# Two transformer layers in fp32: every RMS norm and the GEMMs beside it handled in two parts of the tokens

## The chip, the cores and the metric

One core of a Trainium2 chip runs the whole inference step in one launch. The metric is the device time in microseconds (us) of that core, as the median over several executions; less is better. The engines are PE (TensorE: matrix products; PEld is its weight load), DVE (VectorE), ACT (ScalarE), POOL (GpSimd) and SP (SyncE, which here only issues transfers). The engines run side by side, each through its own list of instructions in the order written, and meet through semaphores.

## The reference, cut to what matters

Two layers (`DEPTH` 2) over 128 context tokens and 512 latent tokens, width 1024. `mixers` stands for four groups of heads (neighbourhood attention A, pooling B, latent attention C, windowed attention D), whose outputs lie side by side in 1024 columns.

```python
def rms_norm(x, g):
    xf = x.astype(jnp.float32)
    xf = xf * lax.rsqrt(jnp.mean(xf * xf, axis=-1, keepdims=True) + EPS)
    return (xf * g.astype(jnp.float32)).astype(x.dtype)

def layer(x, mod, p):                     # mod: six vectors of adaln(cond, w_ada, b_ada)
    sh1, sc1, g1, sh2, sc2, g2 = mod      # one set for the context, one for the latents
    h = rms_norm(x, p['norm1']) * (1 + sc1) + sh1
    mixed = mixers(h @ p['w_in'])         # 1024 -> ten projections -> attention, pooling
    x = x + g1 * (mixed @ p['w_out'])     # 1024 x 1024
    h = rms_norm(x, p['norm2']) * (1 + sc2) + sh2
    z = jax.nn.relu(h @ p['mlp_w1'])      # 1024 x 4096
    return x + g2 * ((z * z) @ p['mlp_w2'])   # 4096 x 1024
```

`adaln` is `silu(cond) @ w_ada + b_ada`, 1024 x 6144 for each layer.

## The kernel before

**Layout.** The residual stream is kept transposed, `xT`: 128 partitions, 8 chunks (`KC`) of 128 channels, 640 tokens (`NTOK`, the context's 128 first). Every fp32 matrix product is made of three products in the faster fp32r type: each operand is split into a rounded half (`_hi`) and the rest (`_lo`), and hi by hi, hi by lo and lo by hi are summed. In the output projection and the MLP, one product over 640 tokens is two matmuls of 320 columns (`HALF`) in two PSUM banks, so `three` issues six matmuls for each weight tile.

**Weights.** They come in units of 1 MB, two buffers, in one order (`weight_units`): per layer nine units of input projections (`cq`, `ckv`, `up`, `naq`, ...), four of the output projection (`wo`, numbers U+9 to U+12, 256 output columns each), then for eight groups (`GROUPS`) of 512 hidden columns two `w1` and two `w2` units (U+13 to U+44). SP's queue loads each, ScalarE rounds it (`split_hi`, recorded at L786), VectorE subtracts (`split_lo`, L1119), each at a hand-written place in the engine's list.

**Products for adaLN.** They are cut into "ticks": some 8 matmuls each on TensorE (L1517), for every fourth a copy of a row on ScalarE, a transposition on TensorE (L1506) and a sum and a product on VectorE (L1130, L1132). They stand at hand-written places as fillers: ticks of the next layer's first part in the gap of layer 0's MLP norm, the "late" ticks of the layer (16 on, 18 of them, `late_ticks`) from its input norm on through its projections, and the last ones (20) in the attention over A and D, where layer 0 puts all 20 (`in_attention`) and layer 1 puts 17 with three behind the sums of its MLP norm.

**A norm.** ScalarE squares chunk after chunk (L820) as soon as the chunk of `xT` is final; VectorE adds the squares up; TensorE sums over the partitions with a matrix of ones (`sums`, L1535, four matmuls); VectorE forms mean plus eps (L1150); ScalarE takes the root, behind a load of its function table (L824, L827); VectorE inverts (L1153). Then, for each of the eight chunks: chunks 0, 1, 4 and 6 are scaled on VectorE (L1178, context and latents apart, 128 and 512 columns) and shifted and rounded on ScalarE (L838), the others are multiplied on GpSimd (L734), scaled and shifted (L843) and rounded (L786) on ScalarE. For each VectorE gives the rest `h_lo` (L1167, L1170). The GEMM behind the norm waits for `h_lo` chunk by chunk:

```python
for k in range(KC):
    if (g, j, cc) == (0, 0, 0):
        pe.wait_ge(h_lo_ready, (2 * l + 1) * KC + k + 1)
    last = three(out, (w[0][:, k, c:c + P], w[1][:, k, c:c + P]), (h_hi[:, k, :], h_lo[:, k, :]), k == 0, k == KC - 1)
```

**The GEMMs beside a norm.** The output projection takes the 8 output chunks `d` in order, all 8 chunks of its input each (`w_out`, L1491); `first_w_out` starts chunk 0 while the last pairs of attention are under way. VectorE gates each result and adds it to `xT` (`add_gated`, L1318: three pieces of 128, 192 and 320 columns), and the square of that chunk can follow. The accumulators alternate between two pairs of banks, so the third chunk waits until the first is gated. The MLP's last group ends with the eight chunks of `w2`, gated in the same way; behind them comes the next layer's input norm and the projection `cq` (`project`, L1563: five tiles of 128 tokens, 24 matmuls of 256 columns each, with the weights as the moving operand), then `ckv`. Behind the second of these, TensorE transposes their results (L1471); later, `up` takes 384 and 512 columns.

The order of all of this on every engine is written out by hand; the code of each engine's loop holds the same sequence.

## Time and profile before

| | |
|---|---|
| median of 3 runs | 1806.52 us (1806.32 to 1810.6) |
| profiled execution | span 1815.3 us; no other time of its own is recorded |
| TensorE matmuls | 1651.7 us busy, 91% of the span |
| TensorE weight loads | 1519.3 us, 84% (beside the matmuls) |
| VectorE | 900.2 us, 50% |
| ScalarE | 648.6 us, 36% |
| GpSimd | 168.5 us, 9% |
| HBM | 88 GB/s over the span |

The span is that of one execution under the profiler, from its first to its last instruction. A busy time adds up an engine's instructions. In the rows below, "idle before" is the time for which an engine stood still ahead of an instruction, and "<-" names what ended it. PEclk is the share of full speed that TensorE's clock was granted. Tensor names stand as out<-in; `ps` is PSUM; L numbers are lines of the kernel (helpers have one line for all their callers).

### The profile page before, as it was taken

The page shows a single profiled execution, that of the slowest core. Times are in us where ns is not written, and L with a number is a line of the kernel's source. Part 1 is how long each engine was busy: PE and PEld are TensorE (multiplying, and loading weights), DVE is VectorE, ACT ScalarE, POOL GpSimd, SP SyncE. Part 2 cuts the span into 40 slices and gives each one's busy share as a digit, 9 for nine tenths or more (in the row PEclk, how much of TensorE's full clock was granted, in tenths as well). Part 3 has the DMA queues.
Part 4 walks back from the last instruction along what each step waited for, and adds up shares of the span by engine and source line. Part 5 has one row for each costly group of instructions (what it writes and reads, how often), then busy time and mean ns, then how long its engine had stood idle before and what let it go on. Part 6 is the DMA issues. An engine that isn't in the chain of part 4 may idle for free.

```text
span 1815.3 us, 28091 instructions
## 1 busy us (share of the span) xinstructions
PE 1651.7 (91%) x11686; PEld 1519.3 (84%) x11686; DVE 900.2 (50%) x1358; ACT 648.6 (36%) x995; POOL 168.5 (9%) x123
## 2 busy tenths in 40 slices
PE   5778897989899999999968798978969999999998
PEld 3755795679799999999958568956969999999998
DVE  3553336744744544444574533486364444444543
ACT  4444543642522122222143554356243122222221
POOL 1002202520100000000010030053010000000000
PEclk8787998999999999999988899989979999999999
DMA  9440343316222222222244004341202222232221
GB/s 311 142 141 1 63 136 94 117 40 203 83 70 70 71 93 71 70 70 72 84 133 141 24 1 106 103 147 56 70 24 90 74 71 70 71 93 70 70 70 58
DMA packets 150598, 160.91 MB, mean 89 GB/s; under 512 B 16134, under 2 KB 132552, under 8 KB 150472
## 3 DMA queue, kind: packets, MB, share of 16 engines
q1 hardware_dynamic: 149768, 158.92, 28.5%
q8 instruction: 92, 1.51, 0.4%
q14 instruction: 34, 0.28, 0.0%
q10 hardware_dynamic: 576, 0.16, 0.0%
q0 software_dynamic: 128, 0.05, 0.0%
HBM read 154.20 MB, written 4.65 MB: 88 GB/s over the span
## 4 chain that ended last, share of the span: by engine, by line
PE 76%; DVE 12%; ACT 7%; issue 2%; POOL 1%; DMA 1%; ACTq 0%; DVEq 0%; SPq 0%; POOLq 0%
PE ps L1491 56%; PE ps L1563 11%; PE ps L1604 4%; PE ps L1616 2%; PE ps L1638 1%; DVE hf L1178 1%; PE ps L1471 1%; POOL pr_a L742 1%; ACT pt_c L786 1%; DVE rstd L1153 1%; DVE extrema L1259 1%; DVE extrema L1276 1%; PE ps L1517 1%; DVE mod L1132 1%; ACT w_hi L786 1%
## 5 line engine op out<-in xcount | busy, mean ns | idle before, releaser
L1491 PE MATMUL ps<-h_hi,w_hi 128*128 128x320 f32 x1280 | 296.1, 313 | 16.7 <-DVE h_lo L1170 13.0
L1318 DVE SCALAR_TENSOR_TENSOR xT<-ps,mod,xT 128x128 f32<-128x128 f32 (+2 forms) x432 | 190.0, 440 | 237.3 <-PE ps L1491 225.9
L786 ACT ACTIVATE w_hi<-w_raw 128x2048 fp32r<-128x2048 f32 (+1 forms) x90 | 171.1, 1901 | 366.8 <-PE ps L1491 357.5
L1491 PE MATMUL ps<-h_lo,w_hi 128*128 128x320 f32 x1280 | 294.1, 311 | 0.0
L1491 PE MATMUL ps<-h_hi,w_lo 128*128 128x320 f32 x1280 | 294.0, 311 | 0.0
L1119 DVE TENSOR_TENSOR w_lo<-w_raw,w_hi 128x2048 fp32r<-128x2048 f32 (+1 forms) x90 | 204.7, 2274 | 138.0 <-ACT w_hi L786 136.9
L1491 PE MATMUL ps<-z_hi,w_hi 128*128 128x320 f32 x1024 | 233.7, 309 | 0.9 <-DVE xT L1318 0.9
L1491 PE MATMUL ps<-z_lo,w_hi 128*128 128x320 f32 x1024 | 233.1, 309 | 0.0
L1491 PE MATMUL ps<-z_hi,w_lo 128*128 128x320 f32 x1024 | 233.1, 309 | 0.0
L1491 PEld LDWEIGHTS ps<-h_hi,w_hi 128*128 128x128 f32 x1280 | 215.9, 190 | 20.2 <-issue 13.0
L1491 PEld LDWEIGHTS ps<-h_lo,w_hi 128*128 128x128 f32 x1280 | 216.7, 190 | 0.0
L1491 PEld LDWEIGHTS ps<-h_hi,w_lo 128*128 128x128 f32 x1280 | 216.0, 190 | 0.0
L1563 PE MATMUL ps<-w_hi,h_hi 128*128 128x256 f32 x560 | 166.3, 297 | 25.2 <-DVE h_lo L1170 12.2
L1416 DVE TENSOR_TENSOR z_sq<-z_relu 128x640 f32<-128x640 f32 x64 | 52.8, 825 | 249.2 <-ACT z_relu L1091 249.1
L1491 PEld LDWEIGHTS ps<-z_hi,w_hi 128*128 128x128 f32 x1024 | 170.8, 188 | 1.2 <-DVE xT L1318 1.2
L1491 PEld LDWEIGHTS ps<-z_lo,w_hi 128*128 128x128 f32 x1024 | 171.1, 188 | 0.0
L1491 PEld LDWEIGHTS ps<-z_hi,w_lo 128*128 128x128 f32 x1024 | 171.0, 188 | 0.0
L1563 PE MATMUL ps<-w_hi,h_lo 128*128 128x256 f32 x560 | 161.9, 289 | 0.0
L1563 PE MATMUL ps<-w_lo,h_hi 128*128 128x256 f32 x560 | 161.8, 289 | 0.0
L1091 ACT ACTIVATE z_relu<-ps 128x640 f32<-128x640 f32 x64 | 45.2, 707 | 306.8 <-PE ps L1491 306.8
L1563 PEld LDWEIGHTS ps<-w_hi,h_hi 128*128 128x128 f32 x560 | 110.5, 197 | 32.9 <-issue 11.1
L1563 PEld LDWEIGHTS ps<-w_hi,h_lo 128*128 128x128 f32 x560 | 111.1, 198 | 0.0
(220 smaller groups left out, 1943.0 us busy)
## 6 DMA issues: line engine op xcount, KB each, us to landing
w_raw<-in_mlp_w SPq DMA_DIRECT2D x64, 1024.0 KB, 5.3
ada_own<-in_w_ada SPq DMA_DIRECT2D x53, 512.0 KB, 4.6
w_raw<-in_w_in SPq DMA_DIRECT2D x16, 1024.0 KB, 6.3
ada_mix<-in_w_ada SPq DMA_DIRECT2D x21, 512.0 KB, 7.2
ada_room<-in_w_ada SPq DMA_DIRECT2D x16, 512.0 KB, 8.8
w_raw<-in_w_out SPq DMA_DIRECT2D x8, 1024.0 KB, 7.1
ada_first<-in_w_ada SPq DMA_DIRECT2D x6, 512.0 KB, 9.0
x_in<-in_x_sample SPq DMA_DIRECT2D x1, 2048.0 KB, 8.6
```

What stands on the lines that cost most here:

```text
L742: do(pool.tensor_tensor(v, v, rinv[:, i % 2, :].unsqueeze(2).broadcast_to(list(v.shape)), ALU.mult), p_normed)
L786: do(nc.scalar.activation(out, in_, ACT.Copy), sem)
L1091: do(nc.scalar.activation(z_relu[:, c % 2, :].rearrange("p (a n) -> p a n", a=2), acc_view(i), ACT.Relu), m_act)
L1119: do(V.tensor_tensor(w_lo[:, n % 2, 0:w], w_raw[:, n % 2, 0:w], f32(w_hi[:, n % 2, 0:w]), ALU.subtract), w_lo_ready)
L1132: do(V.tensor_tensor(m, m, vcol[:, l, R_ADA + c:R_ADA + c + 4].unsqueeze(2).broadcast_to([P, 4, 2]), ALU.add))
L1153: do(V.reciprocal(rstd[:, :], rstd[:, :]), rstd_ready)
L1318: do(V.scalar_tensor_tensor(dst, src, gate[:, m:m + 1], dst, ALU.mult, ALU.add), sem if last else None)
L1416: do(V.tensor_tensor(z_sq[:, c % 2, :], z_relu[:, c % 2, :], z_relu[:, c % 2, :], ALU.mult), z_sq_ready)
L1491: ins = M.matmul(out[:, a_, :], lhs, rhs[:, HALF * a_:HALF * a_ + HALF], start=first and n == 0, stop=last and n == 2)
L1563: last = M.matmul(bank(i % 2)[:, 0:cols], x[p][:, k, :], w[r][:, k, :], start=k == 0 and q == 0, stop=k == kk - 1 and q == 2)
L1604: last = M.matmul(dst, lhs, rhs, start=True, stop=True, skip_group_check=True)
L1616: last = M.transpose(ps[:, c:c + P], probs(i, pair)[:, h, P * j:P * j + P], ident[:, :])
```

## The change

The tokens are handled in two parts around each norm: part 0 is tokens 256 to 639, part 1 tokens 0 to 255 (which hold the context).

- Squares, sums, mean, root, reciprocal and the eight chunks of the norm are made for part 0 and then for part 1, on all engines (`square_x`, `sums`, `mean`, `invert`, `scale_x`, `h_halves`, `h_of` take a part). The load of the root's table stands in part 0 only.
- The output projection becomes two rounds over chunks of its input rows: round 0 takes input chunks 2 to 5 for all 8 output chunks and all tokens, round 1 takes 0, 1, 6 and 7, for part 0 of all 8 output chunks, then for part 1. Each round's result is gated and added to `xT`. Two output chunks of round 0 stand inside the end of attention (`first_w_out`). The weight units are now 512 rows by 512 columns. The sums of part 0 stand behind three chunks of part 1 (`SUM_AFTER`).
- The MLP's first group takes its first hidden chunk for part 0, then the sums of part 1, the other three chunks for part 0, and the four for part 1. The last group's `w2` goes over part 0 and then part 1, with the next layer's sums of part 0 behind three chunks of part 1. The next `cq` takes the three tiles of part 0 first; the sums of part 1 stand within its first tile.
- Accumulators of a part take one bank each; matmuls over a part have 384 or 256 columns.
- In layer 0's MLP norm the next layer's ticks stand two behind each chunk of part 1, the last two behind the sums of part 1. Layer 1's late ticks take layer 0's places (none in the input norm), and its attention takes all 20 of the last ones. The first two units of the output projection are split in the attention (there was one).

The core of the diff (renamed keys, index helpers and the signatures are left out, and so is `square_z`, which is the old code moved into a function):

```diff
+PARTS = ((256, NTOK), (0, 256))
+PART_SEGMENTS = (((1, 256, NTOK),), ((0, 0, CTX), (1, CTX, 256)))
+SPLIT_TILES = (2, 3, 4, 0, 1)
+WO_K = ((2, 3, 4, 5), (0, 1, 6, 7))
...
-        out += [(l, "wo", j) for j in range(D // UW)]
+        out += [(l, "wo", r, j) for r in range(2) for j in range(2)]
...
+SUM_AFTER = 3
...
+            proj += [(l, n, t) for t in (SPLIT_TILES if n in ("cq", "ckv") else range(NT + (n == "ukv")))]
...
-        acc += [(l, "wo", d, "dve") for d in range(KC)] + [(l, "sum2", "dve")]
-        acc += [(l, "z", g, c, "act") for g in range(GROUPS) for c in range(GC)]
+        acc += [(l, "wo", 0, None, d, "dve") for d in range(KC)] + [(l, "wo", 1, 0, d, "dve") for d in range(KC)]
+        acc += [(l, "wo", 1, 1, d, "dve") for d in range(SUM_AFTER)] + [(l, "sum2", 0, "dve")]
+        acc += [(l, "wo", 1, 1, d, "dve") for d in range(SUM_AFTER, KC)]
+        acc += [(l, "z", 0, 0, 0, "act"), (l, "sum2", 1, "dve")] + [(l, "z", 0, 0, c, "act") for c in range(1, GC)]
+        acc += [(l, "z", 0, 1, c, "act") for c in range(GC)]
+        acc += [(l, "z", g, None, c, "act") for g in range(1, GROUPS) for c in range(GC)]
...
+            elif s[1] == "sum2":
+                return (7,)
+            else:
+                p, c = s[3], s[4]
+                if p is not None:
+                    return ((len(PARTS) * c + 2 * p) % 4 if s[1] == "wo" else c % 4,)
...
+        IN_ATTENTION = 20
...
-            cuts = ((0, 0, 4, 9, 14, 18), (0, 8, 8, 12, 15, 18))[min(l, 1)]
+            cuts = (0, 0, 4, 9, 14, 18)
...
+                    r, cols = u[2], slice(512 * u[3], 512 * u[3] + 512)
+                    dst = dst.rearrange("p (k c) -> p k c", k=GC)
+                    for k, of, rows in ((0, 256, 512),) if r == 0 else ((0, 0, 256), (2, 768, 256)):
+                        sp.dma_start(dst[:, k:k + rows // P, :],
+                                     a["w_out"][l, of:of + rows, cols].rearrange("(k p) c -> p k c", p=P))\
+                          .then_inc(w_dma[n % 2], 16)
...
+                if part == 0:
+                    do(nc.scalar.activation(warm[:, :], ones[:, 0:1], ACT.Sqrt))
                 l, name = nrm // 2, ("sum1", "sum2")[nrm % 2]
-                act.wait_ge(m_dve, acc_ix.last_reader(acc_ix.at[(l, name)])[1])
-                do(nc.scalar.activation(rstd[:, :], rstd[:, :], ACT.Sqrt), sqrt_ready)
...
                 split_hi(U + 9)
+                split_hi(U + 10)
...
+                split_hi(U + 11)
+                split_hi(U + 12)
+                def gated(part, d):
+                    act.wait_ge(m_dve, acc_ix.last_reader(acc_ix.at[(l, "wo", 1, part, d)])[1])
+                    square_x(nrm, part, d)
+                for d in range(KC):
+                    gated(0, d)
+                for d in range(KC):
+                    gated(1, d)
+                    if d == SUM_AFTER:
+                        root_x(nrm, 0)
+                    if more:
+                        ada_ticks(48 * (l + 1), range(2 * d, 2 * d + 2))
+                    if d == 4:
+                        split_hi(U + 13)
+                    if d > 4:
+                        h_halves(nrm, 0, (d - 5,))
+                h_halves(nrm, 0, range(3, KC))
+                split_hi(U + 14)
+                if more:
+                    ada_ticks(48 * (l + 1), range(16, 18))
+                root_x(nrm, 1)
+                h_halves(nrm, 1)
...
+                        if d == SUM_AFTER:
+                            root_x(nrm, 0)
+                            split_hi(U + 45)
+                        if d > SUM_AFTER:
+                            h_halves(nrm, 0, (d - SUM_AFTER - 1,))
+                    h_halves(nrm, 0, range(KC - SUM_AFTER - 1, KC))
+                    root_x(nrm, 1)
...
+                        split_lo(45 * l + 8 + j)
...
+                def gated(r, part, d):
+                    i = acc_ix.at[(l, "wo", r, part, d)]
+                    dve.wait_ge(m_done, i + 1)
+                    add_gated(d, part, mod[:, l % 2, GATE1 + d, :], acc_view(i), m_dve)
+                for d in range(KC):
+                    gated(0, None, d)
+                    if d in (3, 7):
+                        split_lo(U + 11 + d // 4)
+                for d in range(KC):
+                    if d:
+                        add_square(nrm, 0, d - 1)
+                    gated(1, 0, d)
+                def more_gated(d):
+                    if d:
+                        add_square(nrm, 1, d - 1)
+                    gated(1, 1, d)
+                    if more:
+                        ada_ticks(48 * (l + 1), range(2 * d, 2 * d + 2))
+                for d in range(SUM_AFTER):
+                    more_gated(d)
+                mean(nrm, 0)
+                more_gated(SUM_AFTER)
+                invert(nrm, 0)
+                more_gated(4)
+                split_lo(U + 13)
+                h_of(nrm, 0, {c: lambda d=c + 5: more_gated(d) for c in range(3)})
+                split_lo(U + 14)
+                if more:
+                    ada_ticks(48 * (l + 1), range(16, 18))
+                mean(nrm, 1)
+                invert(nrm, 1)
+                h_of(nrm, 1)
...
+                if more:
+                    mean(nrm, 0)
+                    more_summed(SUM_AFTER)
+                    invert(nrm, 0)
+                    scales(nrm)
+                    split_lo(U + 45)
+                    h_of(nrm, 0, {c: lambda d=c + SUM_AFTER + 1: more_summed(d) for c in range(KC - SUM_AFTER - 1)})
+                    mean(nrm, 1)
+                    invert(nrm, 1)
+                    h_of(nrm, 1)
...
+                project(l, U, "cq", SPLIT_TILES, 2 * l, {4: lambda: sums(l, "sum1", 1)} if l else {})
...
+                def first_w_out(d):
+                    pe.wait_ge(mix_lo, pair_at[(l, "C", 3, 1)] + 1)
+                    pe.wait_ge(exp_done, signals(pair_at[(l, "D", 3, d)]))
+                    w_out(0, None, d)
+                attention(l, "AD", {2: lambda: wait_read(acc_ix, acc_ix.at[(l, "mix", 1)], m_act, m_dve),
+                                    20: lambda: first_w_out(0), 21: lambda: first_w_out(1)})
+                for d in range(2, KC):
+                    w_out(0, None, d)
+                pe.wait_ge(mix_lo, did["pair"])
+                for d in range(KC):
+                    w_out(1, 0, d)
+                pe.wait_ge(ada_reduced, 12 * (l + 1))
+                more = l + 1 < DEPTH
+                for d in range(KC):
+                    if d == SUM_AFTER:
+                        sums(l, "sum2", 0)
+                    w_out(1, 1, d)
+                    if more:
+                        ada_ticks(48 * (l + 1), range(2 * d, 2 * d + 2))
...
+                z_part(0, 0)
+                sums(l, "sum2", 1)
+                if more:
+                    ada_ticks(48 * (l + 1), range(16, 18))
+                for c in range(1, GC):
+                    z_part(0, c)
+                for c in range(GC):
+                    z_part(1, c)
...
+                w2(U + 43, g, 0, range(4))
+                w2(U + 44, g, 0, range(4, KC))
+                for d in range(KC):
+                    if more and d == SUM_AFTER:
+                        sums(l + 1, "sum1", 0)
+                    w2(U + 43 + d // 4, g, 1, (d,))
```

## Rows read from the trace of the kernel before

**Rows 1.** Chain of work that ended last: start us, us, what

```profile
130.81 5.77 PE ps L1563 x48
...
386.61 5.47 PE ps L1491 x36
...
398.21 51.29 PE ps L1491 x348
...
488.30 425.98 PE ps L1491 x2904
...
1018.40 5.77 PE ps L1563 x48
...
1267.74 5.48 PE ps L1491 x36
...
1355.94 428.05 PE ps L1491 x2904
```

**Rows 2.** Timeline of VectorE, layer 1's MLP norm: start us, us, instruction, idle before

```profile
1330.73 1.39 DVE L1318 SCALAR_TENSOR_TENSOR xT<-ps,mod,xT 128x128 f32<-128x128 f32 x3 [3.90 <-PE ps L1491]
1334.45 0.82 DVE L1150 TENSOR_SCALAR rstd<-ps 128x640 f32<-128x640 f32 x1 [2.33 <-PE ps L1535]
1336.20 4.15 DVE L1153 RECIPROCAL rstd<-rstd 128x640 f32<-128x640 f32 x1 [0.93 <-ACT rstd L827]
...
1342.30 3.47 DVE L1178 SCALAR_TENSOR_TENSOR hf<-xT,acol,rstd 128x128 f32<-128x128 f32 x4
...
1358.21 0.83 DVE L1167 TENSOR_TENSOR h_lo<-hf,h_hi 128x640 fp32r<-128x640 f32 x1 [0.29 <-ACT h_hi L786]
```

**Rows 3.** Windows behind layer 1's projection: busy of PE, PEld, DVE, ACT, POOL; PEclk, DMA

```profile
1330.50:1347.20 16.70, 4.20 (x29) 2.04 (x28) 12.62 (x15) 5.92 (x10) 3.08 (x2) 0.77 0.00 0
1347.20:1362.00 14.80, 13.17 (x53) 12.40 (x54) 12.97 (x15) 12.60 (x18) 3.31 (x2) 0.57 0.00 1
```

**Rows 4.** Timeline of TensorE: the end of the second projection, layer 0 and 1

```profile
92.84 0.38 PE L1471 MATMUL ps<-ident,cq_st 128*128 128x128 f32 x2
...
984.28 0.29 PE L1563 MATMUL ps<-w_lo,h_hi 128*128 128x256 f32 x1
984.40 0.82 PE L1471 MATMUL ps<-ident,cq_st 128*128 128x128 f32 x6
```

**Rows 5.** Waits of TensorE: what waited for what, us in total, times, longest us

```profile
PE ps L1491 <- DVE h_lo L1170: 13.0, 3, 9.8
```

**Rows 6.** Groups by form: busy us, mean ns of one | idle before

```profile
L1119 DVE TENSOR_TENSOR w_lo<-w_raw,w_hi 128x2048 fp32r<-128x2048 f32 x88 | 201.7, 2292 | 109.8 <-ACT w_hi L786 108.6
...
L786 ACT ACTIVATE w_hi<-w_raw 128x2048 fp32r<-128x2048 f32 x88 | 168.6, 1916 | 366.7 <-PE ps L1491 357.5 <-DMA out_na_k_new<-st 4.5 <-DMA w_raw<-in_w_in 1.3
...
L1318 DVE SCALAR_TENSOR_TENSOR xT<-ps,mod,xT 128x320 f32<-128x320 f32 x144 | 79.3, 551 | 5.1
...
L1318 DVE SCALAR_TENSOR_TENSOR xT<-ps,mod,xT 128x128 f32<-128x128 f32 x144 | 50.5, 351 | 227.2 <-PE ps L1491 225.9
...
L843 ACT ACTIVATE hf<-hf,mod,acol 128x128 f32<-128x128 f32 x16 | 7.9, 493 | 0.5
...
L824 ACT ACT_TABLE_LOAD x3 | 3.8, 1283 | 0.1
```

**Rows 7.** Timeline of GpSimd, the same stretch

```profile
1340.50 3.16 POOL L734 TENSOR_TENSOR hf<-xT,rstd 128x640 f32<-128x640 f32 x2 [68.65 <-DVE rstd L1153]
```

**Rows 8.** Timeline of TensorE: last scores over D in attention, layer 0 and 1

```profile
350.07 1.57 PE L1604 MATMUL ps<-d_k,d_q 128*128 128x256 f32 x8
...
1235.56 1.58 PE L1604 MATMUL ps<-d_k,d_q 128*128 128x256 f32 x8
```

**Rows 9.** Timeline of TensorE: matmuls of 384 columns

```profile
997.99 0.34 PE L1563 MATMUL ps<-w_hi,cqT_lo 128*128 128x384 f32 x1
...
1000.82 0.34 PE L1563 MATMUL ps<-w_lo,cqT_hi 128*128 128x384 f32 x1
```

**Rows 10.** DMA issues of the page: KB each, us to landing

```profile
w_raw<-in_w_out SPq DMA_DIRECT2D x8, 1024.0 KB, 7.1
```

More of the change, by code:

```diff
@@ L386, in dma_count @@
         def dma_count(n):
-            return 16 * (n // 2 + 1 + sum(units[m][1] == "up" for m in range(n % 2, n + 1, 2)))
+            return 16 * sum(2 if units[m][1] == "up" or units[m][1:3] == ("wo", 1) else 1 for m in range(n % 2, n + 1, 2))
         def wait_unit_done(eng, n):
@@ L986, in unit @@
                         split_hi(U + n + 1)
-                    for t in range(first, tiles):
+                    order = SPLIT_TILES if name in ("cq", "ckv") else range(first, tiles)
+                    for t in order:
+                        if name == "cq" and t in (2, 3):
+                            h_halves(2 * l, 1, range(4 * t - 8, 4 * t - 4))
                         evacuate(l, name, t, dst(t), cols)
-                        if t == 1 and root_of:
+                        if root_of and t == order[1]:
                             root(l, root_of)
@@ new lines, in more_summed @@
+                def more_summed(d):
+                    if d and more:
+                        add_square(nrm, 1, d - 1)
+                    summed(GROUPS - 1, 1, d)
+                for d in range(SUM_AFTER if more else KC):
+                    more_summed(d)
+                if more:
+                    mean(nrm, 0)
+                    more_summed(SUM_AFTER)
+                    invert(nrm, 0)
+                    scales(nrm)
+                    split_lo(U + 45)
[3 more added lines that the diff above has]
+                    h_of(nrm, 1)
@@ new lines, in z_part @@
+                    out = begin_acc((l, "z", 0, part, c))
+                    s, e = PARTS[part]
+                    cols = slice(P * (c % 2), P * (c % 2) + P)
+                    for k in range(KC):
+                        if c == 0:
+                            pe.wait_ge(h_lo_ready, KC * nth(2 * l + 1, part) + k + 1)
+                        last = three_part(out, (w[0][:, k, cols], w[1][:, k, cols]), (h_hi[:, k, s:e], h_lo[:, k, s:e]),
+                                          k == 0, k == KC - 1)
@@ new lines, in _ @@
+                for n in range(15, 43):
+                    u = units[U + n]
+                    g, j = u[2], u[3]
+                    if u[1] == "w2":
+                        w2(U + n, g, None, range(4 * j, 4 * j + 4))
+                        continue
+                    s = (U + n) % 2
+                    pe.wait_ge(w_lo_ready, U + n + 1)
+                    w = [x[:, s, :].rearrange("p (k c) -> p k c", k=KC) for x in (w_hi, w_lo)]
+                    for cc in range(2):
+                        out = begin_acc((l, "z", g, None, 2 * j + cc))
+                        c = P * cc
+                        for k in range(KC):
+                            last = three(out, (w[0][:, k, c:c + P], w[1][:, k, c:c + P]),
+                                         (h_hi[:, k, :], h_lo[:, k, :]), k == 0, k == KC - 1)
+                        last.then_inc(m_done, 1)
@@ L1829, in _ @@
+                g = GROUPS - 1
+                w2(U + 43, g, 0, range(4))
+                w2(U + 44, g, 0, range(4, KC))
+                for d in range(KC):
+                    if more and d == SUM_AFTER:
+                        sums(l + 1, "sum1", 0)
+                    w2(U + 43 + d // 4, g, 1, (d,))
+                    if not more and d:
+                        turn_result(d - 1)
             turn_result(KC - 1)
```

484 lines of the change are left out of this document (254 added, 230 removed).

## The prediction

> **What bounds the kernel now.** I read the page's shares first, then TensorE's waits, then the chain that ended last, then the timelines of each engine around the four norms. TensorE is busy 91% of the span. The reader is to see in the chain that it is bound by columns in the long GEMMs: 2904 matmuls of 320 columns take 425.98 us, 0.1467 us each [rows 1]. Nothing is to be had there; what can be had is the time around the norms.
>
> Take the norm ahead of layer 1's MLP. The last output-projection matmul leaves TensorE at 1330.5 (the gating behind it starts at 1330.73 [rows 2]). The run of 2904 matmuls from 1355.94 ends at 1783.99 [rows 1], and 24 matmuls ran ahead of it; at 0.1467 us they would have had to start at 1354.5. So the norm costs 24.0 us. The windows show it: TensorE busy 4.20 of 16.7 us, in the sums and in three ada ticks (products of the conditioning, put there to fill; I put one at 0.55 us, an estimate: a third of what the sums leave of the 4.2), then a stretch at a mean granted clock of 0.57, so mostly at 1.2 GHz and not 2.4 [rows 3]. Some 20 us are lost. The same count for layer 0's MLP norm, with 96 matmuls ahead of the run from 488.30 and the projection's end at 449.50, gives 24.7 us [rows 1], with 17 ticks in it, some 9 us at that price. For layer 1's input norm: the two projections behind it end at 984.40 [rows 4], 240 matmuls of 256 columns, 0.120 us from one to the next, before that is 955.6, and the last GEMM ended at about 924.8 (72 of its 3072 matmuls are left behind the run's end at 914.28 [rows 1]): 31 us, with 8 ticks in it. The wait that ends last is for h_lo, from VectorE [rows 5].
>
> Inside such a norm the order is: gating, square, sums, mean, root, reciprocal (4.15 us), then eight chunks of scale, round and subtract. First chunk 13 us after the sums, last chunk at 1359.04, 25 us after them [rows 2].
>
> **What the change does to that chain.** TensorE gets the work of the second 256 tokens (part 1) to do while the first 384 (part 0) are normalised. Part 1 of the output projection is 96 matmuls of 256 columns, 11.5 us. The chain, though, runs on VectorE and ScalarE, and they get more to do inside it. I walk it for layer 1's MLP norm, W being the end of part 0 of the second round. Durations scale from the rows: a gating piece costs 0.218 us plus 1.04 ns per column (551 ns at 320, 351 at 128 [rows 6]), and a square or copy on ScalarE about as 0.2 plus 0.84 ns per column.
>
> W itself comes 1.1 us late: the split of the last unit (2.29 us on VectorE [rows 6]) is queued between the gating of round 0's last chunk and the first of round 1, and the third chunk of round 1 waits for the bank that this gating frees. And the first chunk of part 1 uses the bank of the last of part 0: 1.0 us for its gating.
>
> Then, in us from W: three chunks of part 1 end at 5.3, the sums at 6.8, the mean at 7.6. The root is issued only behind the fourth chunk's square (9.8), and the table load (1.28 us [rows 6]), which lay beside the sums before, is on the path; root done 11.9. Reciprocal of 384 columns, 2.55 us: 14.5. VectorE then adds and gates chunk 4 (15.8), waits until ScalarE has squared it and rounded the next weights (1.92 us [rows 6]), subtracts them (2.29 us): 20.6. Only now come the first scales, each with a gating of chunks 5, 6 and 7 (1.2 us each with its add) before it. First h_lo at 26.4, last at 33.4. TensorE meanwhile is held by the two banks that the gatings free (chunk 6 waits for chunk 4's gating, chunk 7 for chunk 5's) and stands idle for most of 13 us. So the first GEMM matmul comes 26.4 - 6.8 = 20 us after its sums, against 13 before; the 7 us of cover are spent on what was put into the chain.
>
> The second chain is longer than its cover too. The split of the next weights again stands ahead of the mean (ScalarE 1.9, VectorE 2.3, to 37), mean, root and reciprocal of 256 columns take 2.8 (to 40), and the eight chunks of part 1 take 11.4, because ScalarE has 20 short instructions there, 9.4 us with their gaps (two pieces of 128 where before there was a 128 and a 512; 128 columns cost 0.49 us [rows 6]). ScalarE reads the GEMM's first bank only behind them, at 51.4; TensorE, done with part 0 at about 47.5, waits 4 us, and starts at 1.2 GHz again (1.6 us). 96 matmuls of 256 columns end it at W + 64.5, up to 65.9.
>
> Where the GpSimd multiplies run beside VectorE, before's trace has two scales of 128 + 512 columns at 3.47 us, where the gating's form would give 2.2 [rows 2, 6], beside two GpSimd multiplies of 3.16 us together [rows 7]. Whether gating is held up in the same way no row shows. Free is the lower end, used above; held up, each MLP norm costs 1.4 us more; I take 0.7, as both operations are nearest of kind. The Trainium skill (SBUF — State Buffer, "Who interferes with whom") says that a VectorE instruction with two SBUF inputs contends with GpSimd's reads, and one with at most one does not. By it the scales contend, as the trace shows, and the gating, which reads one operand in PSUM, would not: the sum would be 1.4 us lower.
>
> **The sum.** From the end of round 0 (R): after, R + 18.0 + 65.2 = R + 83.2; before, 28.15 for the rest of the projection, 24.0, and 28.15 for the first two weight units, R + 80.3. **Layer 1's MLP norm: +2.9.** The same walk in layer 0 has the ticks between the chunks (two behind each, about 1.0 us), a copy of the ticks' row on ScalarE behind the root, and three ticks whose results VectorE reduces inside the chain: last h_lo at W + 39.5, end at W + 71, R + 89.0 against R + 81.0. **+8.0.** Bounds for each: 6 lower if the chain's pieces overlap better than the order lets me see, 4 higher if TensorE stays at 1.2 GHz through the stalls.
>
> **Layer 1's input norm.** Cover is part 1 of the last MLP group, 11.5 us. No table load here; reciprocal done 12.2 after part 0's end, but the split of the next weights (2.29 us, beside GpSimd) and four gatings stand in the chain: first h_lo at 21, last at 29. In the projection, the fourth and fifth tile wait for banks that ScalarE empties only behind four and eight chunks of part 1: the projection ends at 50 to 51.5, that is at 963.3 to 965, against 970.0 (984.4 [rows 4] less 14.4 for the next 120 matmuls). **-6.**
>
> **Ticks moved.** Eight ticks of layer 1 leave that norm for the stages behind it, as in layer 0. Their price is in the trace, since layer 0 has them there: from the transposes behind the second projection to the run of 48, layer 0 takes 130.81 - 92.84 = 37.97, layer 1 takes 1018.40 - 984.40 = 34.0 [rows 1, 4], and four ticks between the two projections are 1.9. **+5.9** (0 if layer 0 is slow for another reason). Three ticks move into layer 1's last attention: from its first scores to the first projection matmul behind its products layer 0 takes 36.54 us (350.07 to 386.61), layer 1 32.18 (1235.56 to 1267.74) [rows 1, 8]. **+4.4** (0.5 each, so +1.5, at least).
>
> **Small terms.** The tail of attention: behind its 36 matmuls the projection stands until 398.21 for 6.1 us [rows 1], about 4.3 of them, by estimate, transposes and products; the first round reads only pooled and C chunks and needs no wait there: of the 1.8 left I take 1.2 in each layer, **-2.4**. One more weight split early in attention, where VectorE has slack for all but 0.6: **+1.2**. The start: squares in 16 pieces come 2.4 us later, the ticks' reductions no longer run beside GpSimd and give as much back, and by the same walk the first projection ends 2.5 us earlier to 2 later: **-1.5**. The last gating is two pieces, not three: **-0.65**. Width: a 384-column matmul takes 0.177 us ((1000.82 - 997.99) / 16 [rows 9]), with 0.120 that is 0.0036 more than two of 320; 288 pairs in each layer, 0.35 of it per layer already in W: **+1.4**. Weight loads change in shape only (w_out 2 KB runs instead of 1 KB) and are issued before they are due; cover gone, one costs its landing, 7.1 us [rows 10].
>
> Sum: +2.9 + 8.0 - 6 + 5.9 + 4.4 - 2.4 + 1.2 - 1.5 - 0.65 + 1.4 = +13. I shade it to +12 because I twice chose the later of two starts. The profiled execution would go from its span of 1815.3 to 1827. That span lies 8.8 us above the median of the timed runs; the difference carried to 1806.5 gives 1818, slower by 0.65%.
>
> **The rivals.**
> *The cover works.* If VectorE's first h_lo comes at about W + 19 and not 26, because the splits and three gatings fit into its waits, the norms of MLP 0, MLP 1 and the input of layer 1 each lose 7 us more: +12 - 21 = -9, 1797. It decides as soon as the first h_lo comes 5 us earlier than I have it (+12 - 15 = -3). For it: VectorE is busy only 50% of the span. Against: in the stretch that counts it follows one written order, and each item has a producer on ScalarE or TensorE.
> *The ticks cost nothing.* If layer 1's shorter stages had another cause, 10.3 falls away: +2, 1808. Against: the three ticks' rows stand in the gap's place.
> *The clock.* Each MLP norm has four stalls of 3 us and more where before had two or three. If TensorE stays at 1.2 GHz for all work between them, then some 15 us of work between the stalls of each takes up to twice as long; a third of that is 5 us for each norm: +22, 1828.
>
> **How the numbers follow.** Mine 0.48, the clock 0.12, ticks free 0.22, cover 0.18. Differences within 0.3% (5.4 us) can't be told from none. My case has its own spread of about 8 us, so a fifth of it lands within the band, and as much of the ticks' case lands above it: slower 0.60, same 0.22, faster 0.18. The range from 1799 to 1832 leaves out most of the cover case and little else; the likeliest one's own range is 1810 to 1827.
>
> **What would show it.** In the profile after: the first h_lo of part 0 20 us or more behind its sums in layer 1's MLP norm; stalls of TensorE inside part 1 of the projection, released by gating; a gap of about 4 us ahead of part 1 of the first MLP group; layer 1's attention as long as layer 0's; the input norm of layer 1 shorter by 5 to 7 us. The prediction is wrong if TensorE runs part 1 of the projection without a gap, or if the two attention stretches still differ by 4 us.

## The result: slower by about 1.1%, and the profile after

The changed kernel takes 1830.39 us (median of 4 runs, 1821.75 to 1837.16) against 1808.56 us: a ratio of 1.0116 with a 95% interval of 1.009 to 1.0143. A second set gives 1827.97 us (6 runs) against 1807.52 us (17 runs): 1.0108, 1.0088 to 1.0128. That is some 20 us where the forecast had 12.

The profiled executions lie at different points of each kernel's spread. The one before has a span of 1815.3 us; elsewhere the time lies 1.7 to 1.9 us above the span, so by this estimate it took 1817 us, near the highest on record. The one after took 1821.75 us (span 1820.0), the lowest of its four. Their spans differ by 4.7 us only. Both kernels were therefore profiled a second time, unchanged. What differs between two profiles of one kernel is mostly one stage, the attention over C. These are windows of that stage in layer 0 in the kernel before, the kernel before again, and the changed kernel (columns as in [rows 3]):

```profile
130.81:245.01 114.20, 100.34 (x733) 82.03 (x732) 44.28 (x83) 55.69 (x106) 22.11 (x12) 0.91 0.21 43
```

```profile
130.02:239.02 109.00, 96.57 (x733) 81.03 (x732) 44.31 (x83) 55.68 (x106) 22.10 (x12) 0.94 0.20 40
```

```profile
130.02:237.92 107.90, 94.95 (x732) 79.88 (x732) 44.31 (x83) 55.70 (x106) 22.10 (x12) 0.97 0.20 40
```

VectorE, ScalarE and GpSimd have the same work to 0.05 us. What moves with the stage is the granted clock (0.91, 0.94 and 0.97) and TensorE's busy time, and the stage moves in either kernel: 108.6 to 114.3 us before, 107.9 to 111.4 us after.

So the time is read stage by stage. The marks are the ends of long runs of matmuls in the chain that ended last; "projection" is the second one of a layer, "last scores" the start of the last matmuls over D in attention (382.52 and 1264.07 in the kernel before; the rows that [rows 8] calls the last scores, at 350.07 and 1235.56, are earlier ones), R the end of the first half of the output projection (28.15 us before its end in the kernel before, the end of round 0 after), z0 the end of the first MLP group's first GEMM. In the kernel before, R, z0 and the end of the 2688 matmuls lie inside longer runs and are counted from their ends at 0.1467 us a matmul. Two profiles of each kernel, in us:

| stage | before, layer 0 | layer 1 | after, layer 0 | layer 1 |
|---|---|---|---|---|
| start to end of projection | 93.0, 92.0 | | 93.4, 92.5 | |
| last of MLP GEMM to projection (input norm) | | 87.9, 88.3 | | 84.0, 84.0 |
| projection to the run of 48 | 37.8, 38.0 | 33.8, 33.8 | 36.6, 36.3 | 36.4, 36.6 |
| to the projections behind attention over C | 114.2, 109.0 | 114.3, 108.6 | 107.9, 110.3 | 108.7, 111.4 |
| to the last scores | 137.5, 136.8 | 131.4, 132.6 | 135.3, 136.2 | 135.2, 135.8 |
| last scores to R | 38.8, 38.2 | 38.4, 38.4 | 41.2, 42.5 | 41.1, 43.0 |
| R to z0 (MLP norm) | 81.0, 80.8 | 80.2, 80.1 | 91.4, 92.4 | 82.3, 83.0 |
| 2688 matmuls | 394.3 | 394.3 | 394.3 | 394.3 |
| to the end | | 38.4, 38.4 | | 37.9, 37.9 |

In the mean of two profiles the changed kernel is 15.8 us longer: 11.0 in layer 0's MLP norm and 2.5 in layer 1's, 7.0 in the two ends of attention, 6.2 in layer 1's two stages that took ticks, against 4.1 less in the input norm, 3.9 less in attention over C, and smaller sums.

The rows of the chain after, which answer to [rows 1]:

```profile
130.02 5.77 PE ps L1755 x48
...
391.58 22.84 PE ps L1675 x144
...
505.85 394.29 PE ps L1675 x2688
...
1020.48 5.77 PE ps L1755 x48
...
1282.79 22.69 PE ps L1675 x144
...
1387.82 394.29 PE ps L1675 x2688
```

R is the end of each run of 144, at 414.42 and 1305.48; z0 is the start of each run of 2688. VectorE in layer 1's MLP norm, which answers to [rows 2]:

```profile
1330.24 0.56 DVE L1267 TENSOR_SCALAR rstd<-ps 128x384 f32<-128x384 f32 x1 [0.19 <-PE ps L1726]
...
1335.08 2.55 DVE L1273 RECIPROCAL rstd<-rstd 128x384 f32<-128x384 f32 x1 [2.67 <-ACT rstd L898]
1337.67 0.42 DVE L1258 TENSOR_TENSOR rstd<-rstd,sq 128x256 f32<-128x256 f32 x1
1338.13 0.74 DVE L1445 SCALAR_TENSOR_TENSOR xT<-ps,mod,xT 128x128 f32<-128x128 f32 x2
1341.41 2.29 DVE L1233 TENSOR_TENSOR w_lo<-w_raw,w_hi 128x2048 fp32r<-128x2048 f32 x1 [2.54 <-ACT w_hi L854]
...
1344.97 0.62 DVE L1304 SCALAR_TENSOR_TENSOR hf<-xT,acol,rstd 128x384 f32<-128x384 f32 x1
...
1348.86 1.27 DVE L1296 SCALAR_TENSOR_TENSOR h_lo<-hf,mod,h_hi 128x384 fp32r<-128x384 f32 x2
...
1355.92 0.56 DVE L1293 TENSOR_TENSOR h_lo<-hf,h_hi 128x384 fp32r<-128x384 f32 x1
```

And TensorE beside it, with what ended its idle times:

```profile
1324.30 0.36 PE L1716 MATMUL ps<-h_hi,w_hi 128*128 128x256 f32 x1 [0.87 <-DVE xT L1445]
...
1339.01 0.55 PE L1716 MATMUL ps<-h_hi,w_hi 128*128 128x256 f32 x1 [4.57 <-DVE xT L1445]
...
1345.08 0.55 PE L1716 MATMUL ps<-h_hi,w_hi 128*128 128x256 f32 x1 [3.17 <-DVE xT L1445]
...
1349.63 0.66 PE L1716 MATMUL ps<-h_hi,w_hi 128*128 128x384 f32 x1 [1.65 <-DVE h_lo L1296]
...
1374.62 0.55 PE L1716 MATMUL ps<-h_hi,w_hi 128*128 128x256 f32 x1 [3.95 <-issue]
```

Part 0 of round 1 ends at 1323.43 (0.87 us ahead of the first row): that is W. For the last row the view names no releaser; the wait ends as ScalarE has read the GEMM's first bank (over at 1374.52):

```profile
1374.03 0.49 ACT L1174 ACTIVATE z_relu<-ps 128x384 f32<-128x384 f32 x1
```

The reader is to see how the cover is spent. VectorE stands still for the root (2.67 us), inverts, adds and gates chunk 4, stands still for the rounded weights (2.54 us), splits them, and only then scales; the first `h_lo` is there at 1349.5, W + 26. TensorE meanwhile waits twice for a gating, 4.57 and 3.17 us.

### The profile page after: what moved, and what is told of

It is laid out like the page before. It is cut to its first block, busy times and chain, and to the rows that moved or that the text cites. A ratio compares the mean times of both kernels' runs of the same rounds, so it can differ in the third digit from the quotient of the medians.

```text
span 1820.0 us, 28780 instructions
## 1 busy us (share of the span) xinstructions
PE 1645.0 (90%) x11686; PEld 1518.5 (83%) x11686; DVE 933.3 (51%) x1502; ACT 673.4 (37%) x1095; POOL 181.6 (10%) x139
## 4 chain that ended last, share of the span: by engine, by line
PE 75%; DVE 12%; ACT 8%; issue 3%; POOL 1%; DMA 1%; ACTq 0%; DVEq 0%; SPq 0%; POOLq 0%
PE ps L1675 47%; PE ps L1755 10%; PE ps L1716 8%; PE ps L1796 3%; PE ps L1808 1%; PE ps L1830 1%; PE ps L1654 1%; PE ps L1701 1%; POOL pr_a L808 1%; DVE w_lo L1233 1%; ACT w_hi L854 1%; ACT pt_c L854 1%; DVE extrema L1385 1%; DVE extrema L1402 1%; DVE xT L1445 1%
## 5 line engine op out<-in xcount | busy, mean ns | idle before, releaser
L1445 DVE SCALAR_TENSOR_TENSOR xT<-ps,mod,xT 128x128 f32<-128x128 f32 (+3 forms) x480 | 211.1, 440 | 226.7 <-PE ps L1675 181.0
L1675 PE MATMUL ps<-h_hi,w_hi 128*128 128x320 f32 x1024 | 235.5, 311 | 6.2 <-DVE xT L1445 5.1
L1675 PE MATMUL ps<-h_lo,w_hi 128*128 128x320 f32 x1024 | 234.5, 310 | 0.0
L1675 PE MATMUL ps<-h_hi,w_lo 128*128 128x320 f32 x1024 | 234.2, 310 | 0.0
L1675 PE MATMUL ps<-z_hi,w_hi 128*128 128x320 f32 x896 | 204.0, 309 | 0.0
L1675 PEld LDWEIGHTS ps<-h_hi,w_hi 128*128 128x128 f32 x1024 | 171.7, 189 | 7.7 <-issue 6.2
L1564 DVE TENSOR_TENSOR z_sq<-z_relu 128x640 f32<-128x640 f32 (+2 forms) x72 | 54.1, 751 | 230.7 <-ACT z_relu L1174 230.1
L1675 PEld LDWEIGHTS ps<-h_lo,w_hi 128*128 128x128 f32 x1024 | 172.2, 189 | 0.0
L1675 PEld LDWEIGHTS ps<-h_hi,w_lo 128*128 128x128 f32 x1024 | 172.2, 189 | 0.0
L1174 ACT ACTIVATE z_relu<-ps 128x640 f32<-128x640 f32 (+2 forms) x72 | 46.6, 647 | 286.5 <-PE ps L1675 275.9
L1755 PEld LDWEIGHTS ps<-w_hi,h_hi 128*128 128x128 f32 x560 | 111.4, 199 | 36.8 <-issue 15.8
```

The costliest lines, as they stand in the source:

```text
L1174: do(nc.scalar.activation(dst, acc_view(i), ACT.Relu), m_act)
L1445: do(V.scalar_tensor_tensor(dst, src, gate[:, m:m + 1], dst, ALU.mult, ALU.add), sem if k == len(pieces) - 1 else None)
L1564: do(V.tensor_tensor(z_sq[:, c % 2, s:e], z_relu[:, c % 2, s:e], z_relu[:, c % 2, s:e], ALU.mult), z_sq_ready)
L1675: ins = M.matmul(out[:, a_, :], lhs, rhs[:, HALF * a_:HALF * a_ + HALF], start=first and n == 0, stop=last and n == 2)
L1755: last = M.matmul(bank(i % 2)[:, 0:cols], x[p][:, k, :], w[r][:, k, :], start=k == 0 and q == 0, stop=k == kk - 1 and q == 2)
```

## The experiments

**The two kernels again.** No edit.

> The kernel before, unchanged, for more executions and a second profile. Theory (two levels of the clock): the executions of both kernels differ by steps of about 6 us, one for each layer whose attention over C runs its first 22 us at 1.2 GHz and not at 2.4; so the times fall near 1806, 1811 and 1817, and a profile of a run near 1806 shows that stage at 108 us and not 114. Rival (drift): the times spread without steps, and the stage takes 114 us in every profile of this kernel, so that the 6 us per layer are the change's own gain there.

> The changed kernel, unchanged. Theory (two levels): times near 1822, 1828 and 1834; the stage of attention over C takes 108 us in some profiles and 114 in others, all other stages the same to 0.5 us; against the kernel before at equal clock +15 to +17 us, so a ratio of 1.008 to 1.012 over many runs. Rival (drift, or the change slows the clock there for good): the stage is always slow, and the ratio is 1.013 or more.

The kernel before: 1804.54 to 1810.61 us over 12 runs, without steps; the changed one 1822.33 to 1832.35 over 6. The stage does move in both kernels, so the rival's reading of it as a gain of the change falls; but it takes values between (110.3 and 111.4 us), so the "two levels" with steps of 6 us fall too. A later set of the kernel before does have a gap: nine runs at 1804.44 to 1808.24 us and three at 1817.18 to 1817.60. Nor are the other stages the same to 0.5 us: the changed kernel's ends of attention differ by 1.3 and 1.9 us between its two profiles. What sets the clock in attention over C was not tried.

**Layer 1's ticks back at their places.**

```diff
-            cuts = (0, 0, 4, 9, 14, 18)
+            cuts = ((0, 0, 4, 9, 14, 18), (0, 8, 8, 12, 15, 18))[min(l, 1)]
-        IN_ATTENTION = 20
+        def in_attention(l):
+            return 20 if l + 1 < DEPTH else 17
...
+                    project(l, U, "cq", SPLIT_TILES[:3], 2 * l, {4: lambda: sums(l, "sum1", 1)})
+                    ada_ticks(late, late_ticks(l, 0))
+                    project(l, U, "cq", SPLIT_TILES[3:], 2 * l, {})
```

> Layer 1's ticks go back to the places that they had: eight into the wait between the two parts of its input projection, 17 and not 20 in its last attention, three behind the sums of part 1 in its MLP norm. Theory (ticks cost what layer 0 showed): the last attention and the first round of the projection get 6.7 us shorter again (176.3 to 169.7), the stage behind the second projection 2 to 2.5 us, the two projections of layer 1 1.9 us, the MLP norm gains at most 0.5 us: 9 to 11 us less than the changed kernel. Rival (the layers differ for another reason): less than 3 us.

1832.12 us (4 runs), ratio to the kernel before 1.0129 (1.0111 to 1.0147): no gain. In total the rival is nearer; by stages it is not. To the last scores layer 1 takes 133.5 us, layer 0 in the same execution 136.6, so the three ticks of attention are worth 3.1 us (1.7 to 2.3 against layer 1 of the changed kernel); the stage behind the projections gets 1.8 us shorter (34.6), and the MLP norm, which now holds the three ticks, 1.5 to 2.2 (80.8). But the input norm takes 93.8 us and not 84.0. TensorE there in the changed kernel, then in this one:

```profile
956.45 0.58 PE L1755 MATMUL ps<-w_hi,h_hi 128*128 128x256 f32 x1 [5.33 <-ACT cq_st L854]
```

```profile
959.99 0.58 PE L1763 MATMUL ps<-w_hi,h_hi 128*128 128x256 f32 x1 [5.22 <-ACT cq_st L855]
...
969.69 0.64 PE L1709 MATMUL ps<-ada_own,cond 128*32 128x256 f32 x8 [2.38 <-DMA ada_own<-in_w_ada]
...
973.62 0.64 PE L1709 MATMUL ps<-ada_mix,cond 128*32 128x256 f32 x8 [1.82 <-DMA ada_mix<-in_w_ada]
```

The wait for a bank that ScalarE empties (5.33, here 5.22 us) is in both. New are the eight ticks, which hold TensorE from 965.37 to 975.62: 10.25 us, of which it waits 5.2 for the ticks' own weights. In the kernel before, such waits (4.8 us) lay inside the 31 us of the norm; here they lie ahead of the second part's matmuls, on the path.

**Four banks.** The parts of the second round take the banks in turn.

```diff
-                    return ((len(PARTS) * c + 2 * p) % 4 if s[1] == "wo" else c % 4,)
+                    return (c % 4,)
```

> The parts of the second round use all four banks in turn and not two. Theory (the chain on VectorE and ScalarE sets the end): TensorE's stalls of 4.6 and 3.2 us inside part 1 of the projection vanish, but the first h_lo comes at most 2 us earlier, and the stage from the end of round 0 to the end of the first MLP group stays within 2 us of 82.3 us in layer 1 and 91.4 in layer 0. Rival (the banks hold it up): both stages get 5 us or more shorter.

One execution, 1822.35 us. Its chain from R to z0 of layer 1 begins and ends so:

```profile
1307.44 20.98 PE ps L1716 x132
...
1388.42 394.29 PE ps L1675 x2688
```

TensorE's waits in between:

```profile
1349.08 0.66 PE L1716 MATMUL ps<-h_hi,w_hi 128*128 128x384 f32 x1 [12.19 <-DVE h_lo L1296]
```

All waits for a gating are gone, and TensorE stands still 12.19 us in one piece for the first `h_lo`, where it had stood 4.57, 3.17 and 1.65. R to z0 is 81.0 us (82.3 and 83.0), in layer 0 89.1 (91.4 and 92.4), a little more than the 2 us expected. The banks cost 1.3 to 3.3 us; the chain behind them sets the end.

**One gating ahead of the reciprocal.**

```diff
+                more_gated(4)
                 invert(nrm, 0)
-                more_gated(4)
                 split_lo(U + 13)
```

> On VectorE, in the MLP norms alone, the gating of chunk 4 goes ahead of the reciprocal of part 0, into the 2.67 us for which VectorE waited there for the root. Theory (the written order of the chain sets the end, so what is taken out of it comes back whole): ScalarE's square of chunk 4 and its rounding of the next weights move ahead by the reciprocal's 2.6 us and more, the first h_lo comes 3 to 4 us earlier (22.5 us behind the end of part 0, not 26.2), and the stage from the end of round 0 to the end of the first MLP group gets 3 to 4 us shorter in layer 1 (82.3 to about 78.8) and 2 to 4 in layer 0. Rival (TensorE's clock and stalls set the end): less than 1 us.

One execution, 1828.59 us. VectorE in layer 1:

```profile
1343.29 0.74 DVE L1445 SCALAR_TENSOR_TENSOR xT<-ps,mod,xT 128x128 f32<-128x128 f32 x2
1344.90 2.55 DVE L1273 RECIPROCAL rstd<-rstd 128x384 f32<-128x384 f32 x1 [0.87 <-ACT rstd L898]
1347.48 2.29 DVE L1233 TENSOR_TENSOR w_lo<-w_raw,w_hi 128x2048 fp32r<-128x2048 f32 x1
...
1355.61 1.27 DVE L1296 SCALAR_TENSOR_TENSOR h_lo<-hf,mod,h_hi 128x384 fp32r<-128x384 f32 x2
```

The weights are rounded by the time the reciprocal is over: the wait of 2.54 us is gone and that for the root is 0.87. W is 1333.23 here, the first `h_lo` comes at W + 23.0, and R to z0 takes 79.4 us: 2.9 to 3.6 less, as the theory of the order says. In layer 0 it is 91.1 (91.4 and 92.4): 0.3 to 1.3 less, which the rival would give too. There the gating brings two ticks with it, whose sum VectorE now makes ahead of the reciprocal: it waits 2.06 us for their transposition on TensorE, and the first `h_lo` comes no earlier (W + 33.9, in the changed kernel W + 33.5).

**The end of attention.** The first gating of round 0 stands ahead of the last two outputs of attention on VectorE.

```diff
                 for j in range(len(todo) + 4):
+                    if j == len(todo) + 2 and first_gate is not None:
+                        first_gate()
                     if j >= 4:
                         take_out(*todo[j - 4])
```

> VectorE gates the first chunk of round 0 ahead of the last two outputs of attention, where it waits 4.9 us, and not behind them. Theory (the two pairs of banks hold TensorE at the end of attention, not attention itself): the wait of 2.55 us ahead of the third chunk and the six matmuls at the lower clock behind it go, and from the last scores to the end of round 0 takes 37.5 to 38.5 us and not 41.1, in both layers: 5 to 7 us in all. Rival (the third chunk would then wait for something else, or attention's last outputs come later by the gating's 1.4 us): 41 us as now.

In the changed kernel, layer 1, TensorE and then VectorE:

```profile
1264.39 1.57 PE L1796 MATMUL ps<-d_k,d_q 128*128 128x256 f32 x8
...
1282.79 0.87 PE L1675 MATMUL ps<-h_hi,w_hi 128*128 128x320 f32 x2 [2.55 <-DVE xT L1445]
```

```profile
1278.93 0.29 DVE L1421 TENSOR_TENSOR h_lo<-ps,h_hi 128x128 fp32r<-128x128 f32 x1 [4.90 <-ACT h_hi L854]
1280.72 0.29 DVE L1421 TENSOR_TENSOR h_lo<-ps,h_hi 128x128 fp32r<-128x128 f32 x1 [1.50 <-ACT h_hi L854]
...
1281.26 2.81 DVE L1445 SCALAR_TENSOR_TENSOR xT<-ps,mod,xT 128x128 f32<-128x128 f32 x6
```

The third chunk of round 0 needs the bank pair of the first. That chunk had been done since 1272, but its gating is queued behind attention's last output. With the edit:

```profile
1273.76 1.39 DVE L1447 SCALAR_TENSOR_TENSOR xT<-ps,mod,xT 128x128 f32<-128x128 f32 x3
1278.63 0.29 DVE L1421 TENSOR_TENSOR h_lo<-ps,h_hi 128x128 fp32r<-128x128 f32 x1 [3.47 <-ACT h_hi L854]
```

```profile
1279.94 21.33 PE ps L1678 x144
```

The 144 matmuls follow at once and take 21.33 us, not 22.69; the granted clock over their first 3 us is 1.00, where the changed kernel has 0.54. Last scores to R: 37.2 and 37.7 us in the two layers, where the changed kernel has 41.2 to 43.0 and the kernel before 38.2 to 38.8. One execution, 1817.63 us.

**The chain in another order.** The core of the edit on VectorE (ScalarE's list follows it, with the table loaded among the squares of part 0; `SUM_AFTER` is 1, the banks go in turn, the input norm gets the same order):

```diff
-                for d in range(SUM_AFTER):
-                    more_gated(d)
-                mean(nrm, 0)
-                more_gated(SUM_AFTER)
-                invert(nrm, 0)
-                more_gated(4)
-                split_lo(U + 13)
-                h_of(nrm, 0, {c: lambda d=c + 5: more_gated(d) for c in range(3)})
+                more_gated(0)
+                mean(nrm, 0)
+                invert(nrm, 0)
+                h_of(nrm, 0, {1: lambda: more_gated(1), 2: lambda: more_gated(2), 3: lambda: more_gated(3),
+                              4: lambda: split_lo(U + 13), 5: lambda: more_gated(4), 6: lambda: more_gated(5),
+                              7: lambda: (more_gated(6), more_gated(7))})
```

> The same parts, but the chain of each norm in another order: sums of part 0 behind one chunk of part 1 and not three, the table of the root loaded among the squares of part 0, mean and reciprocal of part 0 ahead of the gating of chunks 1 to 7, these spread over the eight chunks of h, the weights split behind the fourth, four banks in turn. The same in layer 1's input norm. Theory (order): in layer 1's MLP norm the first h_lo comes 11 to 14 us behind the end of part 0 (26.2 now), the last 24 to 27 (33.2 now), TensorE runs part 1 of the projection without a stall over 1 us, and the stage from the end of round 0 to the end of the first MLP group takes 68 to 73 us in layer 1 (82.3 now) and 69 to 75 in layer 0 (91.4 now); the input norm 3 to 6 us less than now; 30 us in all, so below the kernel before. Rival (VectorE and ScalarE have too much to do in either order, since two parts mean more instructions): 10 us or less, and still slower than the kernel before.

1809.37 us (10 runs), ratio 0.9998 (0.9974 to 1.0022): the loss is gone, a gain not there. R to z0 takes 75.1 us in layer 1 and 82.8 in layer 0, the input norm 83.2 (0.8 less, where 3 to 6 were expected): the theory holds in kind in the MLP norms, and half of its size is missing. The run changes order, banks and the place of the table load together; of these the banks were tried alone. VectorE and TensorE in layer 1:

```profile
1322.42 2.55 DVE L1284 RECIPROCAL rstd<-rstd 128x384 f32<-128x384 f32 x1 [0.72 <-ACT rstd L898]
...
1329.03 0.62 DVE L1307 SCALAR_TENSOR_TENSOR h_lo<-hf,mod,h_hi 128x384 fp32r<-128x384 f32 x1
...
1346.28 0.56 DVE L1304 TENSOR_TENSOR h_lo<-hf,h_hi 128x384 fp32r<-128x384 f32 x1 [0.68 <-ACT h_hi L854]
```

```profile
1337.67 0.41 PE L1725 MATMUL ps<-h_hi,w_hi 128*128 128x384 f32 x1 [4.36 <-issue]
...
1344.38 0.44 PE L1725 MATMUL ps<-h_hi,w_hi 128*128 128x384 f32 x1 [2.30 <-DVE h_lo L1304]
```

W is 1318.15 here. The first `h_lo` comes at W + 11.5, as expected, but the last at W + 28.7, not W + 24 to 27: eight chunks with seven gatings and a split between them take 17.2 us, and TensorE has only three matmuls for each. It also starts late: the 4.36 us end with the gating of chunk 4 (over at 1337.57), which frees the bank that the GEMM writes first; the split of its weights was over only at 1334.47. In part 1 TensorE stalls twice, for 0.92 and 0.84 us.

**Everything that helped, and two tiles at once.** The order, the end of attention and 17 ticks together, and the GEMM behind each norm taken for two tiles k by k. The diff below leaves out that ScalarE reads the first two results ahead of part 1's norm, that the weights are split one chunk later in the MLP norms, and that the input norm's `cq` goes by pairs of tiles too.

```diff
+                    for k in range(KC):
+                        if cs[0] == 0:
+                            pe.wait_ge(h_lo_ready, KC * nth(2 * l + 1, part) + k + 1)
+                        for c in cs:
+                            if k == 0:
+                                outs[c] = begin_acc((l, "z", 0, part, c))
...
+                z_part(0, (0, 1))
                 sums(l, "sum2", 1)
```

> The other order of the chains, the first gating of round 0 inside the end of attention, 17 ticks and not 20 in layer 1's last attention (the three others behind the sums of part 1), and, new, the GEMM behind each norm taken for two tiles at once, k by k, so that TensorE has twice the work for each h_lo that comes; ScalarE reads the first two of them ahead of part 1's norm. Theory (order and banks, nothing in the two parts themselves): the ends of attention give back 5 to 7 us against the version with the order alone, the ticks 3 to 4, the two tiles at once 3 to 6 us in each MLP norm and 4 to 6 in layer 1's input norm: a profile of 1783 to 1792 us, and a ratio to the kernel before of 0.985 to 0.992. Rival (VectorE's and ScalarE's sums of work set the end by now): the tails and ticks alone, some 9 us, a ratio of 0.994 to 0.997.

1791.01 us (6 runs) against 1808.32 us: a ratio of 0.9918 (0.99 to 0.9937), less time than either kernel. Windows from R to z0 of layer 1 and layer 0:

```profile
1279.94:1355.14 75.20, 63.82 (x413) 60.10 (x412) 55.66 (x94) 42.62 (x74) 8.36 (x8) 0.98 0.14 43
411.51:487.73 76.22, 71.68 (x537) 62.82 (x536) 56.61 (x100) 44.30 (x77) 8.37 (x8) 1.00 0.30 90
```

The ends of attention take 37.2 and 37.3 us (42.4 and 42.6 in the reordered kernel), the largest part of the 18 us against it; layer 1's way to the last scores takes 133.8, the input norm 81.7 (83.2), where 4 to 6 us less were expected. Against the reordered kernel R to z0 is 6.6 us shorter in layer 0 and no shorter in layer 1, where the stage holds three ticks more and TensorE stands 3.70 us for the split weights, and 2.34 us more ahead of the next GEMM. How much of the 6.6 us two tiles at once gave, and how much ScalarE's other order, was not separated. The two waits in layer 1:

```profile
1315.26 0.44 PE L1740 MATMUL ps<-h_hi,w_hi 128*128 128x384 f32 x1 [3.70 <-DVE w_lo L1254]
...
1355.14 0.53 PE L1699 MATMUL ps<-h_hi,w_hi 128*128 128x320 f32 x2 [2.34 <-issue]
```

## Why the prediction came out as it did

**The MLP norms: right.** For layer 1 the walk had the first `h_lo` at W + 26.4, the last at W + 33.4 and the end 65.2 us behind W; the trace has 26.0, 33.1 and 64.4. The term +2.9 measured +2.1 to +2.9. The waits it named are there: the root behind the table, the rounded weights, two gatings for TensorE (I had put their loss at most of 13 us; it is 7.74), 3.95 us ahead of part 1 of the GEMM. In layer 1 the swap, the other order and the four banks by themselves show that this chain, and not the banks, sets the end. In layer 0 +8.0 measured +10.4 to +11.6: the same mechanism, mis-sized, as each step came 1.5 to 2.5 us later (last `h_lo` at W + 41.1, not 39.5). There TensorE's ticks also wait for ScalarE's copies of their rows, queued in the chain; that these waits make up the difference was not tried alone.

```profile
459.45 0.90 PE L1701 MATMUL ps<-ada_own,cond 128*32 128x256 f32 x8 [4.42 <-ACT ada_row L854]
```

**The input norm: right.** -6 with +1.9 for the ticks between the projections is -4.1; it measured -3.9 to -4.3, and the wait for a bank that ScalarE empties (5.33 us) is the one that it named.

**The tails: wrong, and the largest miss.** "The first round reads only pooled and C chunks and needs no wait there", -2.4. Its inputs are ready, but its banks are not: +2.4 to +4.6 in each layer, 7 us in the mean of both profiles, 9.4 from the forecast. I had looked for what TensorE reads there and not for who frees what it writes. In layer 1 the wait is 2.55 us of it, and the matmuls behind it run mostly at 1.2 GHz at first (granted clock 0.54; 144 take 22.69 us and not 21.33); the edit that moves one gating gives all of it back, and a little of the -1.2 that I had foreseen.

**Ticks: in kind right.** +5.9 behind the projections, of which 1.9 lie in the input norm's stage, measured +2.6 to +2.8 there against the 4.0 left, while layer 0's same stage, with its ticks unmoved, got 1.2 to 1.7 shorter for a reason that no run shows. +4.4 in attention measured +2.6 to +4.4, and 3.1 with the other layer of one execution as yardstick. (The marks of that sum, 350.07 and 1235.56, lie among the scores over D and are not the first; they are the same place in both layers, so the difference stands.)

**Small terms.** The early split (+1.2) shows no cost: layer 0's way to the last scores is 0.6 to 2.2 us shorter. The start (-1.5) is +0.4 to +0.5. The last gating (-0.65) is -0.5. No row shows a weight load waited for in the new shape, and the 2688 matmuls take what they took. The width of the matmuls (+1.4) was not read apart from the norms that hold it. As to the gating beside GpSimd, which I had put between free and 1.4 us: the row at 1338.13 lies beside GpSimd multiplies and takes its 0.74 us as elsewhere, the free end.

```profile
1337.78 2.25 POOL L800 TENSOR_TENSOR hf<-xT,rstd 128x384 f32<-128x384 f32 x2 [65.81 <-DVE rstd L1273]
```

The Trainium skill (SBUF — State Buffer, "Who interferes with whom") says that a VectorE instruction with at most one SBUF input, outside the 2-port modes, does not contend with GpSimd, and that one with two contends with a GpSimd instruction that reads SBUF. The trace agrees on the gating, with these 0.74 us.

**The rivals.** The cover does not work in the order as written. In the other order the first `h_lo` comes 14.5 us earlier, and the time is that of the kernel before; the rival had asked for 7 us earlier and put the time at 1797. So an early first `h_lo` is not enough: the last one came only 4.4 us earlier. The ticks are not free. The clock: the MLP norm of layer 1 has a granted clock of 0.88 in its 82.34 us, and no norm shows a cost of 5 us beyond the walk.

**The sum.** That the forecast came as near as it did is in part luck. The ends of attention alone, put right, carry the unshaded +13 to +22, and layer 0's norm adds 3; the two profiles' mean is +15.8 because attention over C was 3.9 us shorter in them, which moves from run to run in either kernel, because both shorter stages of layer 0 gave 2.9, and because the ticks came out 2.2 lower.

## What to carry to other kernels

Splitting a norm to cover it with a neighbouring GEMM adds work to the engines that make the norm; walk their written order, item by item, because every gating, square and weight split that the cover brings is queued in the chain that it was to hide. When a matmul is moved ahead, ask two things: whether its inputs are ready, and who empties the bank that it writes, and behind what that reader is queued. And a filler has a place not only on the engine that it fills, but also behind its own loads.

## What the runs showed that was not expected

The stage of attention over C is granted a different clock from one execution to the next in the same kernel: in layer 0's stage 0.91 and 0.94 of full speed before, 0.97 and 0.94 after, beside times up to 6 us apart in a layer. So the two profiles of the kernel before differ by 11.6 us with no instruction changed, 10.9 of them in this stage, and the 4.7 us between the first two hid most of the loss.

In the reordered kernel a split of weights (two operands in SBUF) beside GpSimd kept its 2.29 us, while the GpSimd multiply of 384 columns that began 0.11 us behind it took 3.03 us, where the changed kernel has 1.00 with VectorE idle beside it; the short VectorE scale that began under that multiply took 1.23 us instead of 0.62. In the changed kernel's input norm the split began behind the multiply, 0.10 us late, and there it was the split that took longer, 3.06 us. In all three it is the one that began second.

```profile
1332.18 2.29 DVE L1244 TENSOR_TENSOR w_lo<-w_raw,w_hi 128x2048 fp32r<-128x2048 f32 x1
...
1334.51 1.23 DVE L1315 SCALAR_TENSOR_TENSOR hf<-xT,acol,rstd 128x384 f32<-128x384 f32 x1
```

```profile
1332.29 3.03 POOL L800 TENSOR_TENSOR hf<-xT,rstd 128x384 f32<-128x384 f32 x1 [4.35 <-DVE h_lo L1307]
```
